# First pair of heads: key mixed and squared, and value tile's low part formed, ahead of the scans; its head sums inside its value tile

## The chip, the cores and the metric

The kernel runs on all 8 cores of one Trainium2 chip; cores 0 to 3 lie on one die, 4 to 7 on the other. The metric is the device time of one execution in microseconds (us) on the slowest core. A core has a tensor engine (PE, with its weight loads as PEld), a vector engine (DVE), a scalar engine (ACT), GpSimd (POOL) and a queue that issues transfers (SP). Each runs its own list of instructions in order and waits on semaphores for the others.

## The reference

Two layers over x of 1024 rows and 1024 columns. Only layer 0's input projection and its second head group touch the change:

```python
hn = rmsnorm(h, norm_w[0])
proj = hn @ w_in
rw = rw + (token_shift(rw) - rw) * mu
r, k, v, xw, xa = split(rw)
decay = exp(-exp(-softplus(-(w0 + tanh(xw) @ w_up)) - 0.5))
a = sigmoid(a0 + xa @ a_up)
kk = k * k_k;  kk = kk / max(sqrt(sum_head(kk * kk)), 1e-12)
k = k * (1 + (a - 1) * k_a)
o_b = rwkv7_scan(r, decay, k, v, -kk, kk * a)
```

There are 8 heads of 64 in this group (RWKV-7), which the kernel takes in 4 pairs. Behind them come the outer parts of layer 0, then layer 1 (windowed attention) and a last norm.

## The kernel before

Everything here happens in `project0`. It turns and scales the rows of x, and multiplies them by the input weights, tile by tile.

**Rows.** The 8 row tiles (128 rows each, `XR`, printed as BK) come in by 8 transfers. For each, ACT squares and sums it and takes a root (`square(t)`, lines 520 to 525), and DVE takes the reciprocal and scales the tile (`norm(t)`, lines 657 to 661). Two tiles make a quarter. PE turns the quarter's 8 column blocks (line 378), ACT keeps the high part of each (HNH, line 535) and DVE the low part (HNL, line 672). In ACT's and DVE's lists the square and the norm of the next quarter's two tiles stand behind the fourth and the eighth block.

**Weight tiles.** A tile of 128 output columns is multiplied in three products, high by high, low by high and high by low, since each float32 operand is split in two. The weights land in WR (even tiles) or A (odd tiles); WH holds the high part and WL the low part. For the first three tiles POOL makes both parts; for tiles 3 on, up to the pairs' end, ACT makes the high part (`cast(n)`, line 545) and DVE the low part (`low(n)`, line 723), and SP loads tile n+2 once tile n's low part is made. The order of tiles is: 0 the shared low-rank tile, 1 key, 2 receptance, 3 value, 4 gate of the first pair, then 5 key, 6 receptance, 7 value, 8 gate of the second pair, and so on. Tiles 0 and 1 run beside the rows, by quarters. From tile 3 on, PE takes the first half of a tile with the high parts first (line 239) and the low weights last (line 242), and the second half with all three products in turn (line 230). A tile n needs the PSUM banks of tile n-2, so PE waits until ACT has kept that tile (`tile_kept`).

**What happens for a pair.** ACT keeps the key tile in two weighted copies (`keep_shares`, lines 560 and 562), DVE adds them with a shift of one row (`mix`, line 685). PE multiplies the low-rank tile up (`low_rank`, line 446), ACT takes two sigmoids (line 587) and a scaled copy (line 591), DVE runs 8 scans (line 692), makes them relative to a chunk's middle, and ends with line 733, which releases ACT's four exponentials (lines 600 to 603). ACT squares the key (line 597), PE sums the squares over each head (`head_sums`, line 425), ACT takes the root (line 606), DVE the reciprocal (line 746), PE spreads it (line 434), and DVE scales the key and forms the scan's operands (lines 750 to 761). Functions of different kinds on ACT need a load of its tables, which stands in its list just ahead of the first of them.

For the first pair `head_sums` stands between the value tile and the gate tile in PE's list; for the others, between the two halves of the value tile.

Of the kernel before, what the change touches and what calls it, by code (L numbers as in the profile page):

```python
# [21 lines left out]
ACT = mybir.ActivationFunctionType  # L22
# [8 lines left out]
KT = D // P  # L31
TT = T // P
# [34 lines left out]
W0_PAIR = 1  # L67
# [178 lines left out]
def project0(nc, sem, chain, PS, psum, x, XR, HNH, HNL, WR, WH, WL, RAW, gk_sb, scanm, A0, RT, BK, VT, QK, GV, SG, G, GG, XB, small, ident,  # L246
# [8 lines left out]
    mixd, kmix, kk, sa = (QK[:, i // 2, i % 2, :] for i in range(4))  # L255
    nrm, cum, e2, sw = (GV[:, i, :] for i in range(4))
    e1a, sq = sw, nrm
# [52 lines left out]
    CAST_HERE = 3  # L310
    tile_bank = [PS[0:2], PS[2:4]]

    def low_part(eng, n):

        if CAST_HERE <= n < at[W0_GLOW]:
            eng.wait_ge(w_low, n - CAST_HERE + 1)
        elif n < CAST_HERE:
            eng.wait_ge(w_cast, 2 * n + 2)
        else:
            eng.wait_ge(w_cast, 2 * CAST_HERE + 2 + n - at[W0_GLOW])  # L320

    with nc.Block() as block:
# [46 lines left out]
        def _(pe):  # L369
# [36 lines left out]
            def tile(n, between=None):  # L406
                low_last = n >= CAST_HERE and n != at[W0_GLOW]
                if low_last:
                    pe.wait_ge(w_high, n - CAST_HERE + 1)
                else:  # L410
                    low_part(pe, n)
                if n >= 2:
                    pe.wait_ge(tile_kept, n - 1)
                for i in range(len(spans(W0_ORDER[n]))):
                    if i and between:
                        between()
                    last = part(n, i, low_last=low_last and i == 0)
                last.then_inc(tile_done, 1)
# [43 lines left out]
            for p in range(PAIRS):  # L462
                k, r, v = (at[W0_PAIR + 3 * p + j] for j in range(3))
                if p == 1:
                    tile(k, between=lambda: spread(0))
                    low_rank(1)
                elif p:
                    tile(k)
                tile(r)
                if p == 0:  # L470
                    pe.wait_ge(low_in, 48)
                    pe.wait_ge(xw_tanh, 1)
                    low_rank(0)
                tile(v, between=(lambda: head_sums(p)) if p else None)
                if p == 0:
                    head_sums(p)
                    tile(v + 1)
                else:
                    spread(p)
                    tile(v + 1)  # L480
                if 0 < p < PAIRS - 1:
                    low_rank(p + 1)
            def diagonal_blocks(half):
# [30 lines left out]
        def _(act):  # L514
# [14 lines left out]
            for i in range(TT // 2):  # L529
                if i == 0:  # L530
                    act.wait_ge(const_in, 16 * len(const_loads))
                for k in range(KT):
                    g = i * KT + k
                    act.wait_ge(turned, g + 1)
                    act.activation(HNH[:, k, i * 2 * P:(i + 1) * 2 * P], PS[4 + g % 4][:, 0:2 * P], ACT.Copy,
                                   scale=col("norm0", k)).then_inc(kept_high, 1)
                    if k % 4 == 3 and 2 * i + 2 + k // 4 < TT:
                        square(2 * i + 2 + k // 4)

            def cast(n):  # L540

# [26 lines left out]
            def query(j):  # L568
                keep(at[W0_GLA + j], QK[:, 0, j, tail], ACT.Copy, base=T0, scale=HEAD_SCALE)
                cast(at[W0_GLA + j] + 3)  # L570

            act.wait_ge(pad, 2)
            keep_shares(0, col("mu_x"), now_xv[:, 0:1], xw)
            cast(3)
# [2 lines left out]
            for p in range(PAIRS):  # L577
                k, r, v = (at[W0_PAIR + 3 * p + j] for j in range(3))
                if p == 0:
                    keep_shares(1, col("mu_k", p), now_kr[:, p:p + 1], kmix)  # L580
                    cast(k + 3)
                act.wait_ge(low_done, p + 1)
                for j, bias in enumerate(("w0", "a0")):
                    if p:
                        act.wait_ge(read, 2 * p - 1 + j)
                    for h in range(2):
                        ins = act.activation((sw, sa)[j][:, h * HB:(h + 1) * HB], PS[4 + 2 * j + h][:], ACT.Sigmoid,  # L587
                                             bias=col(bias, p))
                    ins.then_inc(low_kept, 1)
                act.wait_ge(low_kept, 3 * p + 2)  # L590
                act.activation(mixd, sa, ACT.Identity, scale=col("k_a", p), bias=nka[:, p:p + 1]).then_inc(low_kept, 1)
                if p:
                    cast(k - 1 + 3)
                    keep_shares(1 + 3 * p, col("mu_k", p), now_kr[:, p:p + 1], kmix)
                    cast(k + 3)
                act.wait_ge(mixed, 2 + 3 * p)
                act.activation(sq, kmix, ACT.Square, scale=col("k_k", p)).then_inc(kk_sq, 1)
                keep_shares(2 + 3 * p, col("mu_r", p), now_kr[:, PAIRS + p:PAIRS + p + 1], RT[:, p, :], base=T0)
                act.wait_ge(rel_done, p + 1)
                act.activation(G[:, p, :], G[:, p, :], ACT.Exp, scale=-DECAY)  # L600
                act.activation(e2, cum, ACT.Exp, scale=DECAY)
                act.activation(e1a, e1a, ACT.Exp, scale=-DECAY)
                act.activation(cum, cum, ACT.Exp, scale=-DECAY).then_inc(exps, 1)
                cast(r + 3)
                act.wait_ge(kk_sum, p + 1)
                act.activation(nrm[:, 0:TAIL], psum[:, 4, 0:TAIL], ACT.Sqrt).then_inc(kk_nrm, 1)
                keep_shares(3 + 3 * p, col("mu_v", p), now_xv[:, 1 + p:2 + p], VT[:, p, :])
                cast(v + 3)
                gate(4 + p)
# [45 lines left out]
        def _(dve):  # L655
# [9 lines left out]
            for i in range(TT // 2):  # L665
                if i == 0:
                    dve.wait_ge(const_in, 16 * len(const_loads))
                cols = slice(i * 2 * P, (i + 1) * 2 * P)
                for k in range(KT):
                    g = i * KT + k  # L670
                    dve.wait_ge(kept_high, g + 1)
                    dve.scalar_tensor_tensor(out=HNL[:, k, cols], in0=PS[4 + g % 4][:, 0:2 * P], scalar=col("norm0", k),  # L672
                                             in1=HNH[:, k, cols].bitcast(F), op0=ALU.mult, op1=ALU.subtract
                                             ).then_inc(kept_low, 1)
                    if k % 4 == 3 and 2 * i + 2 + k // 4 < TT:
                        norm(2 * i + 2 + k // 4)

            def link(ins):

# [43 lines left out]
                dve.tensor_tensor(WL[:, n % 2], landing(n), WH[:, n % 3].bitcast(F), ALU.subtract).then_inc(w_low, 1)  # L723

            mix(0, xw)
            for p in range(PAIRS):
                k, r, v = (at[W0_PAIR + 3 * p + j] for j in range(3))
                if p:
# [2 lines left out]
                running_sums(cum, sw)  # L731
                relative(cum, cum, G[:, p, :])
                dve.tensor_tensor(e1a, cum, sw, ALU.subtract).then_inc(rel_done, 1)
                mix(1 + 3 * p, kmix)
                low(v)
                dve.wait_ge(low_kept, 3 * p + 3)
                link(dve.tensor_tensor(BK[:, 0, p, :], kmix, mixd, ALU.mult))
                mix(2 + 3 * p, RT[:, p, :], cols=tail)
# [1436 lines left out]
```

## Time and profile before

| | |
|---|---|
| three runs | 559.87, 560.59 (median), 561.61 us |
| profiled execution | 560.34 us |
| its span, slowest core (core 6) | 558.4 us |
| spans of the 8 cores | 553.4 to 558.4 us |
| PE busy, share of the span | 510.3 us, 91% |
| DVE, ACT, POOL busy | 63%, 49%, 19% |

The span runs from the first to the last instruction of the slowest core; the execution's time is 1.9 us more than it. The page cuts the span into 40 slices of 14 us, each digit a busy share in tenths:

```profile
PE   0989499799999999999989999899999998998995
...
DVE  1753735876766699999945765455665257484462
ACT  3856672965858536541145355656654241212332
...
PEclk9999789799999999999999999999999999999998
```

PE is nearly always busy. Its clear gaps are the start, and the slices at 56 to 70 us and 98 to 112 us, where the clock that it is granted is low too. A wait elsewhere on another engine costs nothing while PE has work.

### The profile page before, as it was taken

How to read it: one execution, taken by the hardware profiler on the slowest of the kernel's cores; microseconds unless marked ns; L12 is line 12 of the kernel's file. 1: busy time of each engine (PE TensorE's matmuls, PEld its weight loads, DVE VectorE, ACT ScalarE, POOL GpSimd, SP SyncE). 2: the span in 40 equal slices, each digit the busy share in tenths (PEclk: the TensorE clock that was granted, in tenths of full speed). 3: DMA queues.
4: the chain of work that ended last, by engine and by line, in shares of the span. 5: the costliest groups of instructions: out<-in, count | busy, mean ns of one | idle time of the engine just before them, and what ended most of it. 6: DMA issues, size and time to landing. Idle time of an engine off the chain costs nothing. (4 is left out here: it accounts for less than half of the span.)

```text
span 558.4 us, 12490 instructions; the slowest of 8 cores (553.4 to 558.4 us)
## 1 busy us (share of the span) xinstructions
PE 510.3 (91%) x5216; PEld 426.4 (76%) x5216; DVE 349.8 (63%) x694; ACT 272.8 (49%) x505; POOL 103.9 (19%) x99
## 2 busy tenths in 40 slices
PE   0989499799999999999989999899999998998995
PEld 0788387578787788888879999788887653897883
DVE  1753735876766699999945765455665257484462
ACT  3856672965858536541145355656654241212332
POOL 1401000000000531431300000443412000633601
PEclk9999789799999999999999999999999999999998
DMA  7801021211412221222000000350000069478400
GB/s 226 289 2 39 9 68 54 97 38 39 114 38 76 79 75 43 74 83 75 0 7 4 4 4 5 115 192 1 1 1 1 2 199 328 117 222 236 144 1 38
DMA packets 11975, 43.84 MB, mean 78 GB/s; under 512 B 2480, under 2 KB 3600, under 8 KB 11408
## 3 DMA queue, kind: packets, MB, share of 16 engines
q1 hardware_dynamic: 11920, 43.05, 25.0%
q8 instruction: 41, 0.67, 0.5%
q14 instruction: 14, 0.11, 0.1%
HBM read 42.49 MB, written 0.52 MB: 77 GB/s over the span
## 5 line engine op out<-in xcount | busy, mean ns | idle before, releaser
L239 PE MATMUL ps<-HNH,WH 128*128 128x512 f32 (+2 forms) x208 | 68.9, 350 | 4.4 <-ACT VQ L562 4.4
L239 PE MATMUL ps<-HNL,WH 128*128 128x512 f32 (+2 forms) x208 | 67.4, 343 | 0.0
L230 PE MATMUL ps<-HNH,WH 128*128 128x512 f32 (+2 forms) x176 | 63.0, 358 | 0.3 <-DVE HNL L672 0.3
L230 PE MATMUL ps<-HNH,WL 128*128 128x512 f32 (+2 forms) x176 | 61.7, 351 | 0.0
L230 PE MATMUL ps<-HNL,WH 128*128 128x512 f32 (+2 forms) x176 | 61.5, 350 | 0.0
L239 PEld LDWEIGHTS ps<-HNH,WH 128*128 128x128 f32 x208 | 40.2, 193 | 14.3 <-issue 9.0
L242 PE MATMUL ps<-HNH,WL 128*128 128x512 f32 (+2 forms) x208 | 42.0, 346 | 7.8 <-DVE WL L723 7.8
L239 PEld LDWEIGHTS ps<-HNL,WH 128*128 128x128 f32 x208 | 40.2, 193 | 4.4
L242 PEld LDWEIGHTS ps<-HNH,WL 128*128 128x128 f32 x208 | 33.9, 195 | 12.5 <-DVE WL L723 8.2
L230 PEld LDWEIGHTS ps<-HNH,WH 128*128 128x128 f32 x176 | 34.1, 194 | 6.2 <-issue 1.6
L1469 ACT ACTIVATE VU<-ps 64x512 f32<-64x512 f32 x32 | 18.8, 586 | 39.7 <-PE ps L1226 39.7
L1173 POOL TENSOR_TENSOR KBG<-BK,G 128x256 f32<-128x256 f32 x30 | 18.4, 633 | 103.6 <-POOLq L873 82.7
L230 PEld LDWEIGHTS ps<-HNL,WH 128*128 128x128 f32 x176 | 34.0, 193 | 4.3
L230 PEld LDWEIGHTS ps<-HNH,WL 128*128 128x128 f32 x176 | 34.1, 194 | 4.0
L1394 DVE TENSOR_TENSOR VS<-VQ,ps 64x512 f32<-64x512 f32 x15 | 10.4, 692 | 31.7 <-PE ps L1226 31.7
L360 POOL TENSOR_TENSOR WL<-WR,WH 128x1024 fp32r<-128x1024 f32 x8 | 20.4, 2546 | 45.2 <-PE ps L230 39.6
L360 POOL TENSOR_TENSOR WL<-SG,WH 128x1024 fp32r<-128x1024 f32 x1 | 2.4, 2379 | 130.0 <-PE ps L230 130.0
L560 ACT ACTIVATE RAW<-ps,par 128x512 f32<-128x512 f32 (+1 forms) x22 | 14.2, 645 | 25.2 <-PE ps L230 25.2
L378 PE MATMUL ps<-ident,BK 128*128 128x128 f32 x64 | 10.8, 317 | 15.6 <-DVE BK L661 15.2
L805 DVE TENSOR_TENSOR VQ<-VQ 128x480 f32<-128x480 f32 (+14 forms) x30 | 23.8, 793 | 1.0
L1784 POOL CAST WO1H<-BK 128x1024 fp32r<-128x1024 f32 x8 | 8.5, 1062 | 73.0 <-POOLq L1552 54.4
L692 DVE TENSOR_TENSOR_SCAN GV<-scanm,GV 128x128 f32<-128x128 f32 x48 | 15.8, 402 | 9.3 <-ACT GV L587 9.2
(312 smaller groups left out, 1209.1 us busy)
## 6 DMA issues: line engine op xcount, KB each, us to landing
WR<-in_w0t SPq DMA_DIRECT2D x15, 512.0 KB, 3.7
GV<-in_w1t SPq DMA_DIRECT2D x10, 512.0 KB, 5.6
BK<-in_x SPq DMA_DIRECT2D x8, 512.0 KB, 11.8
A<-in_w0t SPq DMA_DIRECT2D x8, 512.0 KB, 3.7
WO<-in_wout SPq DMA_DIRECT2D x1, 4096.0 KB, 16.7
BK<-in_wout SPq DMA_DIRECT2D x1, 4096.0 KB, 23.2
W1B<-in_w1t SPq DMA_DIRECT2D x8, 512.0 KB, 5.2
RAW<-in_w0t SPq DMA_DIRECT2D x6, 512.0 KB, 3.7
```

The costliest lines, as they stand in the source:

```text
L230: last = pe.matmul(out, a, b, start=(k == 0 and i == 0), stop=(k == n - 1 and i == 2))
L239: pe.matmul(out, ah, b, start=(k == 0 and i == 0), stop=False)
L242: last = pe.matmul(out, lows(k)[0], highs(k)[1], start=False, stop=(k == n - 1))
L360: ins = pool.tensor_tensor(WL[:, n % 2], landing(n), WH[:, n % 3].bitcast(F), ALU.subtract)
L378: last = pe.transpose(PS[4 + g % 4][:, j * P:(j + 1) * P], XR[:, 2 * i + j, k * P:(k + 1) * P], ident[:])
L560: act.activation(RAW[:, n % 2, c0 + 1:c0 + 1 + width], bank[:, 0:width], ACT.Copy, scale=mu)
L692: ins = dve.tensor_tensor_scan(dst[:, i:i + P], scanm[:], src[:, i:i + P], 0.0, ALU.mult, ALU.add)
L805: link(dve.tensor_tensor(step[:, :, :, 0:r], step[:, :, :, 0:r], x[:, :, :, r:r + 1].to_broadcast([P, 2, NC, r]), ALU.mult))
L1173: ins = pool.tensor_tensor(KBG[d % 2][:, :, i, :], BK[:, i, :, cols(d)], G[:, :, d:d + 1].to_broadcast([P, PAIRS, C]), ALU.mult)
L1394: dve.tensor_tensor(VS[(c + 1) % 2][low], SD, by_head(BANK_S, low), ALU.add).then_inc(s["s_kept"], 1)
L1469: act.activation(dst, src, ACT.Copy).then_inc(s[done], 1)
L1784: pool.tensor_copy(high[:, k, :], raw[:, k, :]).then_inc(wo1_split, 1)
```

## The change

There are two parts.

**Rows.** A helper `following(i, k)` now says which row tiles are squared (ACT) and scaled (DVE) behind block k of quarter i. In quarter 0, tiles 2 and 3 both come behind the eighth block; they came behind the fourth and the eighth. In quarters 1 to 3 nothing moves.

**First pair.** On DVE the low part of tile 3 (value) and the mix of the key stand directly behind the first mix, ahead of the scans. On ACT the key is squared directly behind the sigmoids, ahead of the scaled copy, and the high part of tile 4 (gate) is made behind that copy; it stood ahead of the sigmoids. On PE the head sums stand between the halves of tile 3, as for the other pairs. Pairs 1 to 3 keep their order.

```diff
--- before.py
+++ after.py
@@ -310,6 +310,12 @@
     CAST_HERE = 3
     tile_bank = [PS[0:2], PS[2:4]]
 
+    def following(i, k):
+
+        if i == 0:
+            return (2, 3) if k == KT - 1 else ()
+        return (2 * i + 2 + k // 4,) if k % 4 == 3 and 2 * i + 2 + k // 4 < TT else ()
+
     def low_part(eng, n):
 
         if CAST_HERE <= n < at[W0_GLOW]:
@@ -471,13 +477,10 @@
                     pe.wait_ge(low_in, 48)
                     pe.wait_ge(xw_tanh, 1)
                     low_rank(0)
-                tile(v, between=(lambda: head_sums(p)) if p else None)
-                if p == 0:
-                    head_sums(p)
-                    tile(v + 1)
-                else:
+                tile(v, between=lambda: head_sums(p))
+                if p:
                     spread(p)
-                    tile(v + 1)
+                tile(v + 1)
                 if 0 < p < PAIRS - 1:
                     low_rank(p + 1)
             def diagonal_blocks(half):
@@ -534,8 +537,8 @@
                     act.wait_ge(turned, g + 1)
                     act.activation(HNH[:, k, i * 2 * P:(i + 1) * 2 * P], PS[4 + g % 4][:, 0:2 * P], ACT.Copy,
                                    scale=col("norm0", k)).then_inc(kept_high, 1)
-                    if k % 4 == 3 and 2 * i + 2 + k // 4 < TT:
-                        square(2 * i + 2 + k // 4)
+                    for t in following(i, k):
+                        square(t)
 
             def cast(n):
 
@@ -568,6 +571,11 @@
             def query(j):
                 keep(at[W0_GLA + j], QK[:, 0, j, tail], ACT.Copy, base=T0, scale=HEAD_SCALE)
                 cast(at[W0_GLA + j] + 3)
+
+            def squared_key(p):
+
+                act.wait_ge(mixed, 2 + 3 * p)
+                act.activation(sq, kmix, ACT.Square, scale=col("k_k", p)).then_inc(kk_sq, 1)
 
             act.wait_ge(pad, 2)
             keep_shares(0, col("mu_x"), now_xv[:, 0:1], xw)
@@ -578,7 +586,6 @@
                 k, r, v = (at[W0_PAIR + 3 * p + j] for j in range(3))
                 if p == 0:
                     keep_shares(1, col("mu_k", p), now_kr[:, p:p + 1], kmix)
-                    cast(k + 3)
                 act.wait_ge(low_done, p + 1)
                 for j, bias in enumerate(("w0", "a0")):
                     if p:
@@ -587,14 +594,17 @@
                         ins = act.activation((sw, sa)[j][:, h * HB:(h + 1) * HB], PS[4 + 2 * j + h][:], ACT.Sigmoid,
                                              bias=col(bias, p))
                     ins.then_inc(low_kept, 1)
+                if p == 0:
+                    squared_key(p)
                 act.wait_ge(low_kept, 3 * p + 2)
                 act.activation(mixd, sa, ACT.Identity, scale=col("k_a", p), bias=nka[:, p:p + 1]).then_inc(low_kept, 1)
                 if p:
                     cast(k - 1 + 3)
                     keep_shares(1 + 3 * p, col("mu_k", p), now_kr[:, p:p + 1], kmix)
                     cast(k + 3)
-                act.wait_ge(mixed, 2 + 3 * p)
-                act.activation(sq, kmix, ACT.Square, scale=col("k_k", p)).then_inc(kk_sq, 1)
+                    squared_key(p)
+                else:
+                    cast(k + 3)
                 keep_shares(2 + 3 * p, col("mu_r", p), now_kr[:, PAIRS + p:PAIRS + p + 1], RT[:, p, :], base=T0)
                 act.wait_ge(rel_done, p + 1)
                 act.activation(G[:, p, :], G[:, p, :], ACT.Exp, scale=-DECAY)
@@ -672,8 +682,8 @@
                     dve.scalar_tensor_tensor(out=HNL[:, k, cols], in0=PS[4 + g % 4][:, 0:2 * P], scalar=col("norm0", k),
                                              in1=HNH[:, k, cols].bitcast(F), op0=ALU.mult, op1=ALU.subtract
                                              ).then_inc(kept_low, 1)
-                    if k % 4 == 3 and 2 * i + 2 + k // 4 < TT:
-                        norm(2 * i + 2 + k // 4)
+                    for t in following(i, k):
+                        norm(t)
 
             def link(ins):
 
@@ -723,6 +733,8 @@
                 dve.tensor_tensor(WL[:, n % 2], landing(n), WH[:, n % 3].bitcast(F), ALU.subtract).then_inc(w_low, 1)
 
             mix(0, xw)
+            low(at[W0_PAIR + 2])
+            mix(1, kmix)
             for p in range(PAIRS):
                 k, r, v = (at[W0_PAIR + 3 * p + j] for j in range(3))
                 if p:
@@ -731,8 +743,9 @@
                 running_sums(cum, sw)
                 relative(cum, cum, G[:, p, :])
                 dve.tensor_tensor(e1a, cum, sw, ALU.subtract).then_inc(rel_done, 1)
-                mix(1 + 3 * p, kmix)
-                low(v)
+                if p:
+                    mix(1 + 3 * p, kmix)
+                    low(v)
                 dve.wait_ge(low_kept, 3 * p + 3)
                 link(dve.tensor_tensor(BK[:, 0, p, :], kmix, mixd, ALU.mult))
                 mix(2 + 3 * p, RT[:, p, :], cols=tail)
```

ACT's list at the first pair, from the last copy of the key tile to the table load ahead of the exponentials; GV is first the sigmoid, then (line 597) the squared key, VQ the key and the second sigmoid. Before:

```order
L562 ACTIVATE VQ<-ps,small 128x512
L545 ACTIVATE WH<-WR 128x1024
L587 ACT_TABLE_LOAD
L587 ACTIVATE GV<-ps,par 128x512 x2
L587 ACTIVATE VQ<-ps,par 128x512 x2
L591 ACTIVATE VQ<-VQ,small,par 128x1024
L597 ACTIVATE GV<-VQ,par 128x1024
L560 ACTIVATE RAW<-ps,par 128x258
L562 ACTIVATE RT<-ps,small 128x256
L600 ACT_TABLE_LOAD
```

The same stretch after (the line numbers are the changed file's):

```order
L565 ACTIVATE VQ<-ps,small 128x512
L594 ACT_TABLE_LOAD
L594 ACTIVATE GV<-ps,par 128x512 x2
L594 ACTIVATE VQ<-ps,par 128x512 x2
L578 ACTIVATE GV<-VQ,par 128x1024
L600 ACTIVATE VQ<-VQ,small,par 128x1024
L548 ACTIVATE WH<-WR 128x1024
L563 ACTIVATE RAW<-ps,par 128x258
L565 ACTIVATE RT<-ps,small 128x256
L610 ACT_TABLE_LOAD
```

The gate tile's cast (WH<-WR) moved from ahead of the sigmoids' table load to behind the scaled copy, and the square moved ahead of that copy. No table load was added or taken away.

DVE's list at the same place, from the first mix (SG) to the low part of tile 4 (WL<-WR). Before:

```order
L685 TENSOR_TENSOR SG<-SG,RAW 128x1024
L692 SCALAR_TENSOR_TENSOR GV<-scanm,GV 128x128 x8
L701 COPY small<-GV 128x16
L702 TENSOR_TENSOR G<-small 128x15
L703 TENSOR_TENSOR G<-G,GV 128x15
L704 TENSOR_TENSOR GV<-GV,small 128x1024
L733 TENSOR_TENSOR GV<-GV 128x1024
L685 TENSOR_TENSOR VQ<-VQ,RAW 128x1024
L723 TENSOR_TENSOR WL<-A,WH 128x1024
L737 TENSOR_TENSOR BK<-VQ 128x1024
L685 TENSOR_TENSOR RT<-RT,RAW 128x256
L723 TENSOR_TENSOR WL<-WR,WH 128x1024
```

After:

```order
L695 TENSOR_TENSOR SG<-SG,RAW 128x1024
L733 TENSOR_TENSOR WL<-A,WH 128x1024
L695 TENSOR_TENSOR VQ<-VQ,RAW 128x1024
L702 SCALAR_TENSOR_TENSOR GV<-scanm,GV 128x128 x8
L711 COPY small<-GV 128x16
L712 TENSOR_TENSOR G<-small 128x15
L713 TENSOR_TENSOR G<-G,GV 128x15
L714 TENSOR_TENSOR GV<-GV,small 128x1024
L745 TENSOR_TENSOR GV<-GV 128x1024
L750 TENSOR_TENSOR BK<-VQ 128x1024
L695 TENSOR_TENSOR RT<-RT,RAW 128x256
L733 TENSOR_TENSOR WL<-WR,WH 128x1024
```

Two instructions, the low part of tile 3 and the key's mix, moved from behind line 733 to ahead of the scans, in the other order.

DVE's list in quarter 0, from the scaling of row tile 0 on. After (before, one reciprocal and one scaling stood behind the fourth of the eight HNL rows):

```order
L669 RECIPROCAL small<-small 128x1
L671 TENSOR_SCALAR BK<-BK,small 128x1024
L669 RECIPROCAL small<-small 128x1
L671 TENSOR_SCALAR BK<-BK,small 128x1024
L682 SCALAR_TENSOR_TENSOR HNL<-ps,par,HNH 128x256 x8
L669 RECIPROCAL small<-small 128x1
L671 TENSOR_SCALAR BK<-BK,small 128x1024
L669 RECIPROCAL small<-small 128x1
L671 TENSOR_SCALAR BK<-BK,small 128x1024
L682 SCALAR_TENSOR_TENSOR HNL<-ps,par,HNH 128x256 x4
```

Both norms of the next quarter's tiles now stand together behind all eight low parts.

## Rows read from the trace of the kernel before

**Rows 1.** Windows, core 6: stretch and length; busy by engine; PEclk, DMA share, GB/s.

```profile
60.00:68.00 8.00, 0.21 (x1) 0.21 (x2) 7.79 (x15) 3.35 (x6) 0.00 (x0) 0.71 0.00 0
68.00:73.50 5.50, 5.50 (x14) 4.24 (x14) 3.24 (x4) 5.47 (x8) 0.00 (x0) 0.50 0.54 156
100.00:110.00 10.00, 7.37 (x22) 5.94 (x23) 7.70 (x8) 9.61 (x15) 0.00 (x0) 0.66 0.24 73
...
170.00:550.00 380.00, 366.90 (x4410) 309.29 (x4409) 245.53 (x523) 162.60 (x334) 93.13 (x89) 1.00 0.25 77
```

**Rows 2.** Waits of PE, core 6: total us, times, longest.

```profile
PE ps L242 <- DVE WL L723: 7.8, 1, 7.8
...
PE ps L1683 <- DVE VQ L1655: 1.7, 1, 1.7
```

**Rows 3.** Timeline of PE: start, us, instruction, [idle before, releaser].

```profile
56.08 0.47 PE L239 MATMUL ps<-HNH,WH 128*128 128x512 f32 x1 [0.30 <-ACT VQ L562]
...
78.01 0.64 PE L425 MATMUL ps<-GV,bdones 128*32 128x256 f32 x8
...
81.56 0.47 PE L239 MATMUL ps<-HNH,WH 128*128 128x512 f32 x1
...
85.29 1.98 PE L242 MATMUL ps<-HNH,WL 128*128 128x512 f32 x8
87.19 0.71 PE L434 MATMUL ps<-GV,SG 32*128 32x256 f32 x8
```

**Rows 4.** Timeline of DVE, same columns.

```profile
59.55 2.63 DVE L692 TENSOR_TENSOR_SCAN GV<-scanm,GV 128x128 f32<-128x128 f32 x8 [7.96 <-ACT GV L587]
...
65.25 1.22 DVE L685 TENSOR_TENSOR VQ<-VQ,RAW 128x1024 f32<-128x1024 f32 x1
```

**Rows 5.** Timeline of ACT, same columns.

```profile
55.83 1.05 ACT L545 ACTIVATE WH<-WR 128x1024 fp32r<-128x1024 f32 x1
...
58.20 1.26 ACT L587 ACTIVATE GV<-ps,par 128x512 f32<-128x512 f32 x2
...
60.65 1.24 ACT L591 ACTIVATE VQ<-VQ,small,par 128x1024 f32<-128x1024 f32 x1
66.51 1.15 ACT L597 ACTIVATE GV<-VQ,par 128x1024 f32<-128x1024 f32 x1 [4.62 <-DVE VQ L685]
...
68.40 1.28 ACT L600 ACT_TABLE_LOAD   x1
69.69 0.22 ACT L600 ACTIVATE G<-G 128x16 f32<-128x16 f32 x1
...
73.71 1.28 ACT L606 ACT_TABLE_LOAD   x1
78.72 0.38 ACT L606 ACTIVATE GV<-ps 128x256 f32<-128x256 f32 x1 [3.72 <-PE ps L425]
...
81.28 1.09 ACT L545 ACTIVATE WH<-WR 128x1024 fp32r<-128x1024 f32 x1
```

**Rows 6.** Timelines of PE, ACT, DVE and POOL in the row stage.

```profile
13.22 3.85 PE L378 MATMUL ps<-ident,BK 128*128 128x128 f32 x16 [13.22 <-DVE BK L661]
...
15.57 1.05 ACT L523 ACTIVATE A<-BK 128x1024 f32<-128x1024 f32 x1
...
16.94 1.55 ACT L535 ACTIVATE HNH<-ps,par 128x256 fp32r<-128x256 f32 x4
...
17.27 2.01 DVE L661 TENSOR_SCALAR BK<-BK,small 128x1024 f32<-128x1024 f32 x1
...
20.95 0.75 DVE L661 TENSOR_SCALAR BK<-BK,small 128x1024 f32<-128x1024 f32 x1
...
16.35 2.38 POOL L360 TENSOR_TENSOR WL<-A,WH 128x1024 fp32r<-128x1024 f32 x1
```

**Rows 7.** Core 5: a row of PE's timeline, then windows as in Rows 1.

```profile
28.13 1.82 PE L378 MATMUL ps<-ident,BK 128*128 128x128 f32 x8 [1.97 <-DVE BK L661]
...
28.30:31.30 3.00, 3.00 (x16) 3.00 (x16) 1.76 (x4) 2.59 (x5) 0.00 (x0) 0.51 0.02 5
```

## The prediction

> **What bounds the kernel now.** I read the page's engine totals first: PE is busy for 91% of the span, so only stretches where it stands still, or runs at its low clock, can give time back. The windows locate them [rows 1]. From 60 to 68 us PE works 0.21 us, and from 68 to 73.5 us it is busy all the time at a granted clock of 0.50, its level of 1.2 GHz instead of 2.4. From 170 to 550 us it works 366.90 of 380 us at clock 1.00. Next the waits of PE, to see who ended the stop: 7.8 us in one piece, line 242 waiting for the low part of the value tile's weights, DVE line 723 [rows 2]. Then the timelines, for why that low part is late. DVE stood idle for 7.96 us until 59.55, then ran the scans, and reached the key's mix only at 65.25 [rows 4]; the low part comes behind it. So a piece of work that needed neither the sigmoids nor the scans was queued behind both, beside an idle DVE. ACT in turn waited 4.62 us for the same mix before it could square the key [rows 5], and that square stood ahead of the receptance copies and the exponentials.
>
> **Part 1, DVE.** The low part of tile 3 and the key's mix, 1.22 us each (the mix by its row, the low part taken as the same form) [rows 4], go into the 7.96 us of idle. Their cover is 7.96 against 2.44 us; the low part's weights were there before PE's first half began, and the mix needs the key's copies, which end at 55.9 (ACT's next row starts at 55.83, and its rows overlap by about 0.1 [rows 5]). So the scans are not pushed back, and PE's 7.8 us wait goes. The move also lets SP issue tile 5's load some 15 us earlier, into an otherwise empty queue (DMA share 0.00 from 60 to 68 us [rows 1]); I count it as nothing, since that load was not waited for.
>
> **Part 2, ACT up to the exponentials.** The cast of tile 4 stood from 55.83 and, with the table load, put the sigmoids at 58.20 [rows 5]. Without the cast the load starts as the last copy ends, at 55.94 (55.83 and the overlap), and takes 1.29 (68.40 to 69.69 [rows 5]): sigmoids at 57.25, 0.95 earlier. DVE's scans follow at 59.55 - 0.95 = 58.60 and line 733 ends at 65.3 - 0.95 = 64.4. On ACT: sigmoids 2.45 (58.20 to 60.65), to 59.7; square about 1.05 when it follows directly, to 60.7; scaled copy 1.2, to 61.9; cast 1.0, to 62.8; receptance copies 0.8 (66.51 to 68.40 less the square), to 63.6; table load 1.29, to 64.9. That is behind 64.4, so ACT, not DVE, now times the exponentials: 64.9 against 69.69.
>
> **Part 3, what is late next.** From the first exponential to the next table load ACT takes 73.71 - 69.69 = 4.02, that load 1.29, and root plus value copies 81.28 - 78.72 = 2.56, with 0.1 for the last one's end [rows 5]. The root then waits for nothing, if the head sums are there: 64.9 + 4.02 + 1.29 + 2.66 = 72.9. PE, from 56.08 [rows 3]: high half 3.73 (81.56 to 85.29), low weights 1.90 (to 87.19), to 61.7; the square is ready at 60.7, so the head sums start at once. Head sums and gate tile take 3.55 together (78.01 to 81.56), and the second half is 24 products at 3.73/16 = 0.233, 5.6 us. Sum: 56.08 + 3.73 + 1.90 + 3.55 + 5.6 = 70.9. Tile 5 needs the banks of tile 3, that is the end of ACT's value copies, so it starts at 72.9, not at 70.9: a new wait of 2.0 us for ACT. It started at 81.56. The gain is 81.56 - 72.9 = **8.65 us**. Tile 4's low part (DVE near 67) and tile 5's cast (68.9) come in time. From there on every instruction has the same predecessors as before, so the stretch up to 110 us, with its own low clock [rows 1], and all that follows shift as a whole. Within the 8.65, 5.8 is idle time and 2.9 is what the 5.5 us and more at half clock cost.
>
> One page bears on the loads. By the Trainium skill (ScalarE: Activation LUTs, What ACT_TABLE_LOAD costs) a switch of tables costs about 2.66 us, the load and a drain. Here 68.40 to 69.69 is load and next instruction, 1.29, so the trace does not show that drain; by the page the three loads would put tile 5 up to 4.1 us later, at 77.0.
>
> **Part 4, rows.** On core 6 the third scaling on DVE took 2.01 us instead of 0.75, beside POOL's line 360, which ran from 16.35 to 18.73 [rows 6]. Now ACT keeps blocks 4 to 7 as they are turned (last turn at 17.07) until 17.5, and the two squares with their roots take 1.37 each (15.57 to 16.94): 18.9 and 20.3. Reciprocal and scaling of tile 3 then end at 20.3 + 0.2 + 0.75 + a little = 21.3, against 20.95 + 0.75 = 21.7. PE's next turns start **0.4 us** earlier. The bounds: the 1.26 us of the slow scaling on one side (-1.3), and one square that moves onto the path on the other (+1.4); the two act together here, and I take -0.4. On a core whose third scaling had started ahead of POOL's instruction, the same sum gives a loss of about 0.5 instead. The rule behind it stands in the Trainium skill (SBUF — State Buffer, two separate sides): the port pair that DVE and POOL share is an exclusive lock, whoever starts first has it for the whole instruction. The 2.01 us here agree.
>
> **The clock.** A new stop of 2.0 us could bring the low clock back. On core 6 the 1.7 us stop at line 1683 [rows 2] lies in the stretch from 170 us with clock 1.00 [rows 1]. On core 5 a stop of 1.97 us was followed by 3 us at 0.51 [rows 7]: a loss of 3.0 x 0.5 = 1.5 us. The new stop is of that second size. Each core would fall or not by itself, and the slowest of eight counts, so I take +1.5 on a slow core, less 0.3 because that need not be the very slowest one: +1.2. Bounds: 0 and 2.9, what the fall at 68 us cost. By the Trainium skill (TensorE: Matmul & The Clock Gate, HAM oscillation) an idle gap must be longer than this one to throttle the engine; by that rule the term is 0.
>
> **Sum.** From the profiled execution's own time: 560.34 - 8.65 - 0.4 + 1.2 = **552.5 us**. It lies 0.25 below the median of the runs shown, which changes nothing.
>
> **Rivals.**
> *The clock holds on all slow cores.* For it: the 1.7 us stop did nothing. Against it: core 5. 560.34 - 9.05 = 551.3.
> *ACT is later than I sum.* Its chain from 55.94 to 72.9 is unbroken, 17 us with no slack; 0.1 lost at each of some fifteen instructions, or rows that cost their upper bound instead of gaining, add 1.5 to 2: 554.3. By the page's drain it would be 552.5 + 4.1 = 556.6, in the same case at its end. Against it: each length is a row of the same instruction in the same order.
> *The wait is only passed on.* If the pairs behind were held by something that this change doesn't move (a load timed from the start), the gain would end there: about 559 to 560.5, no change. Against it: each load's issue hangs on the low part two tiles ahead, and shifts.
> *Slower.* The stretch behind runs at clock 1.00 for 380 us. With PE denser between 60 and 73 us on all cores, the chip could grant less in what follows. It decides from the point where the mean clock there falls below (380 - 9)/380 = 0.976; at 0.97 the 366.90 us of work would take 11 us more, 562.5. Nothing in the profile speaks for it; PE is already busy at 97% there. The Trainium skill (TensorE: Matmul & The Clock Gate, the peak-current limiter in Part 1) says that dense matmuls on three cores of a die bring all to 13/16; eight cores at 1.00 do not agree.
>
> **How the numbers follow.** Forecast 0.50 (own range 551.7 to 553.7); clock holds 0.25; ACT later 0.17; passed on 0.05; slower 0.03. The range for 8 in 10 takes in the first two and most of the third: 550.5 to 555.0. About 0.3%, 1.7 us, is what a measurement of this kernel can tell from no change. Faster by more than that: 0.92 (the first three). Within it 0.05, slower 0.03.
>
> **What would show it.** Right: PE's 7.8 us wait for line 723's low part is gone; scans start 0.9 to 1 us earlier relative to PE's first half of tile 3; head sums wait for nothing; one wait of 1.7 to 2.4 us for ACT's value copies ahead of tile 5, which starts 16.8 us behind tile 3 instead of 25.5; clock 1.00 up to that wait, and on some cores 0.50 behind it; core 6's turns of quarter 1 near 21.3. The pattern from tile 5 on has the same lengths. Wrong: a wait of PE for the head sums' square or for tile 4's low part, a table load more on ACT, a stop of over 3 us, or the end less than 5 us earlier though tile 5 started 8 us earlier.

## The result, and the profile after

| | before | after |
|---|---|---|
| time, median (range), 4 executions each | 560.93 (559.87 to 561.61) us | 552.75 (552.34 to 553.25) us |
| ratio after to before | | 0.9856, 95% interval 0.9837 to 0.9875 |
| profiled execution; its span | 560.34; 558.4 us | 553.16; 551.4 us |
| PE busy | 510.3 us, 91% | 508.6 us, 92% |

By the medians the change made the kernel 8.2 us faster, 1.4% by the ratio. The forecast was 552.5 us.

In the experiments below some cores of a die, mostly in pairs, ran for long stretches at a lower granted clock (0.81 in e4's profile) in many executions of several kernels, the one before among them; those times are left out, which leaves one of e2 and one of e4, and of e4's profile only the four cores that were undisturbed at the first pair are read.

The slowest core of the profile after is core 7. The clearest reading is again PE's waits. Columns: total, times, longest, in us.

```profile
PE ps L384 <- DVE BK L671: 16.2, 4, 13.9
PE ps L239 <- ACT VQ L565: 6.5, 3, 4.1
PE ps L1696 <- DVE VQ L1668: 1.7, 1, 1.7
```

The 7.8 us for the value tile's low part, first of [rows 2], is gone from the list. The wait for ACT's copies counted two pieces before; it has a third, which the timeline of PE shows, at 73.28. (Columns here and in all timelines: start, us, instruction, idle before and what ended it.)

```profile
56.36 0.47 PE L239 MATMUL ps<-HNH,WH 128*128 128x512 f32 x1 [0.30 <-ACT VQ L565]
60.09 1.98 PE L242 MATMUL ps<-HNH,WL 128*128 128x512 f32 x8
62.00 0.64 PE L431 MATMUL ps<-GV,bdones 128*32 128x256 f32 x8
70.06 1.12 PE L242 MATMUL ps<-HNH,WL 128*128 128x256 f32 x8
73.28 0.47 PE L239 MATMUL ps<-HNH,WH 128*128 128x512 f32 x1 [2.10 <-ACT VQ L565]
95.98 0.76 PE L239 MATMUL ps<-HNH,WH 128*128 128x512 f32 x1 [4.08 <-ACT VQ L565]
```

Tile 3 starts at 56.36 and runs through: high half, low weights at 60.09, head sums at 62.00 with no wait, second half, gate tile. Tile 5 starts at 73.28, that is 16.92 us behind tile 3; in [rows 3] it was 81.56 - 56.08 = 25.48. The difference is 8.56 us. Core 6 is the upper end: over the eight cores before the distance was 24.5 to 25.5 us, since the low clock behind the stop cost them differently, and after it is 16.9 on all eight, so it shrank by 7.6 to 8.6 us. DVE and ACT between them, same core:

```profile
51.90 1.22 DVE L733 TENSOR_TENSOR WL<-A,WH 128x1024 fp32r<-128x1024 f32 x1
56.25 1.23 DVE L695 TENSOR_TENSOR VQ<-VQ,RAW 128x1024 f32<-128x1024 f32 x1 [3.13 <-ACT VQ L565]
58.89 2.64 DVE L702 TENSOR_TENSOR_SCAN GV<-scanm,GV 128x128 f32<-128x128 f32 x8 [1.41 <-ACT GV L594]
```

```profile
57.53 1.27 ACT L594 ACTIVATE GV<-ps,par 128x512 f32<-128x512 f32 x2
59.83 1.17 ACT L578 ACTIVATE GV<-VQ,par 128x1024 f32<-128x1024 f32 x1
...
63.82 1.28 ACT L610 ACT_TABLE_LOAD   x1
65.11 0.22 ACT L610 ACTIVATE G<-G 128x16 f32<-128x16 f32 x1
...
69.14 1.28 ACT L616 ACT_TABLE_LOAD   x1
70.43 0.39 ACT L616 ACTIVATE GV<-ps 128x256 f32<-128x256 f32 x1
70.71 0.68 ACT L563 ACTIVATE RAW<-ps,par 128x512 f32<-128x512 f32 x1
```

The low part sits at 51.90 in DVE's idle time, and even with the mix there are 1.41 us to spare ahead of the scans. ACT has no gap from 57.53 on, and its root (70.43) and value copies (70.71) are what PE now waits for.

The windows of core 7, and for comparison two rows of PE's timeline and one window of core 0 (a window: stretch and length; busy by engine; granted clock, DMA share, GB/s):

```profile
60.00:68.00 8.00, 8.00 (x42) 6.03 (x41) 7.31 (x13) 7.97 (x10) 0.00 (x0) 1.00 0.01 2
...
74.30:77.60 3.30, 3.30 (x9) 2.53 (x9) 0.00 (x0) 1.47 (x2) 0.00 (x0) 0.51 0.51 159
95.00:102.00 7.00, 6.02 (x15) 4.78 (x16) 6.12 (x6) 6.61 (x10) 0.00 (x0) 0.54 0.27 77
```

```profile
72.28 0.47 PE L239 MATMUL ps<-HNH,WH 128*128 128x512 f32 x1 [2.10 <-ACT VQ L565]
93.38 0.76 PE L239 MATMUL ps<-HNH,WH 128*128 128x512 f32 x1 [4.09 <-ACT VQ L565]
74.30:77.60 3.30, 3.30 (x16) 2.73 (x15) 0.00 (x0) 0.47 (x2) 0.00 (x0) 1.00 0.42 148
```

From 60 to 68 us PE works all 8.00 us where it worked 0.21 [rows 1]. Behind the new stop core 7's clock fell to 0.51 and it did 9 products where core 0, with a stop of the same 2.10 us and clock 1.00, did 16. On all eight cores the distance from tile 5's start to the next stop's end (95.98 - 73.28 on core 7, 93.38 - 72.28 on core 0) says which had which: 21.1 us on cores 0, 2, 3 and 6, and 22.7 us on cores 1, 4, 5 and 7. So the fall costs 1.6 us. The four cores where it fell are also the four slowest (spans 550.2 to 551.4 against 548.8 to 549.4).

From the end of the second stop to the end of the span took 453.1 to 455.8 us on the eight cores before and 454.6 to 455.6 after: behind the pair the kernel is the same, only earlier.

### The profile page after: what moved, and what is told of

Its sections match the earlier page's. It is cut to its first block and busy times, and to the rows that moved or that the text cites. A ratio compares the mean times of both kernels' runs of the same rounds, so it can differ in the third digit from the quotient of the medians.

```text
span 551.4 us, 12490 instructions; the slowest of 8 cores (548.8 to 551.4 us)
## 1 busy us (share of the span) xinstructions
PE 508.6 (92%) x5216; PEld 425.4 (77%) x5216; DVE 349.1 (63%) x694; ACT 273.1 (50%) x505; POOL 103.9 (19%) x99
## 5 line engine op out<-in xcount | busy, mean ns | idle before, releaser
L230 PE MATMUL ps<-HNH,WL 128*128 128x512 f32 (+2 forms) x176 | 61.2, 348 | 0.0
L239 PEld LDWEIGHTS ps<-HNH,WH 128*128 128x128 f32 x208 | 40.8, 196 | 16.4 <-issue 10.9
L242 PE MATMUL ps<-HNH,WL 128*128 128x512 f32 (+2 forms) x208 | 40.3, 336 | 0.0
L1482 ACT ACTIVATE VU<-ps 64x512 f32<-64x512 f32 x32 | 18.8, 586 | 39.7 <-PE ps L1239 39.7
L230 PEld LDWEIGHTS ps<-HNL,WH 128*128 128x128 f32 x176 | 33.7, 191 | 4.2
L230 PEld LDWEIGHTS ps<-HNH,WL 128*128 128x128 f32 x176 | 33.7, 192 | 3.9
L242 PEld LDWEIGHTS ps<-HNH,WL 128*128 128x128 f32 x208 | 32.9, 189 | 4.1
L384 PEld LDWEIGHTS ps<-ident,BK 128*128 128x128 f32 x64 | 8.1, 159 | 18.6 <-issue 13.8
```

The costliest lines, as they stand in the source:

```text
L230: last = pe.matmul(out, a, b, start=(k == 0 and i == 0), stop=(k == n - 1 and i == 2))
L239: pe.matmul(out, ah, b, start=(k == 0 and i == 0), stop=False)
L242: last = pe.matmul(out, lows(k)[0], highs(k)[1], start=False, stop=(k == n - 1))
L384: last = pe.transpose(PS[4 + g % 4][:, j * P:(j + 1) * P], XR[:, 2 * i + j, k * P:(k + 1) * P], ident[:])
L1482: act.activation(dst, src, ACT.Copy).then_inc(s[done], 1)
```

## The experiments

The readings in the table are from each kernel's profile, over its cores. "Tile 3 to 5" is from the start of the value tile to that of the second pair's key tile on PE; "stop" is PE's idle time ahead of tile 5; "clock fell" counts the cores where the clock fell behind tile 5's start: the distance from there to the end of the next stop, the same work in the first six kernels, is then 22.5 to 22.7 us and not 21.1. In e6 and e7 that stop is gone, and the distance to the third low-rank product (line 452) is read instead, 35.3 and not 33.7.

| kernel | time us | tile 3 to 5 | stop | clock fell |
|---|---|---|---|---|
| changed kernel | 552.75 | 16.9 | 2.1 | 4 of 8 |
| e1 pair part only | 552.29 | 16.9 | 2.1 | 3 of 8 |
| e3 DVE's part only | 554.18 | 17.5 | 2.7 | 8 of 8 |
| e4 ACT's list put back | 552.62 (one) | 17.5 | 1.2 and 1.4 | 0 of 4 |
| e9 head sums behind the tile | 553.03 | 16.9 | 2.1 | 5 of 8 |
| e5 value tile kept ahead of the root | 549.99 | 15.2 | 0.4 | 0 of 8 |
| e6 the same idea at the second pair | 549.73 | 16.9 | 2.1 | 6 of 8 |
| e7 e5 and e6 together | 545.15 | 15.2 | 0.4 | 0 of 8 |

**e1, the pair's part alone.** The two lines that put tiles 2 and 3 together are taken out of the changed kernel:

```diff
     def following(i, k):
 
-        if i == 0:
-            return (2, 3) if k == KT - 1 else ()
         return (2 * i + 2 + k // 4,) if k % 4 == 3 and 2 * i + 2 + k // 4 < TT else ()
```

> The changed kernel with its rows part undone (row tiles 2 and 3 squared and scaled behind the fourth and the eighth block again); the first pair as changed. Theory: the gain of 8.65 us in PE's stop belongs to the pair's part alone, and the rows part is worth 0.4 us on the cores where the third scaling runs beside POOL's instruction. So 0 to 1 us slower than the changed kernel, about 553.2, ratio to before 0.986 to 0.988; tile 5 starts 16.9 us behind tile 3 as in the changed kernel; the turns of quarter 1 start 7.7 us behind those of quarter 0 on some cores and 8.5 to 9.7 on others. Rival (the rows part carries much of the gain, by bringing the whole start forward): 555 or more.

Measured: 552.29 us (552.11 to 552.83), ratio 0.9853 (0.9834 to 0.9873), not to be told from the changed kernel's 0.9856. The gain that the times can show is in the pair's part; the 0.4 us of the rows part (e2) is smaller than their spread. It came out 0.5 us faster, not up to 1 us slower as I expected; the four executions of either kernel spread over 0.7 and 0.9 us, and the clock falls on other cores in each, so 0.5 us is no difference.

**e2, the rows part alone.** The kernel before, with `following` as in the change and nothing else.

> The kernel before with the rows part alone. Theory: the turns of quarter 1 start 8.1 us behind those of quarter 0 on every core; ratio 0.998 to 1.000, about 560.3. PE's 7.8 us stop for line 723's low part stays. Rival 1 (a square moves onto the path): 561.5 to 562. Rival 2 (the rows part carries much of the gain): under 558.

The one time is 558.78 us, against 560.07 to 561.04 for the kernel before on that chip, so the time alone settles little. The trace settles more. From the first turn to the low-rank product (line 446 before, 452 here) took 40.6 us on most cores without the rows part (e1, e3), 41.7 and 42.2 on two of those sixteen cores and 39.7 on two. With it (this kernel and the changed one) it took 40.0 to 40.7 on all sixteen, 40.2 on most; in e5, e6 and e7, which have the rows part too, up to 41.0. PE's turns, on the slowest core of this kernel:

```profile
13.01 3.86 PE L384 MATMUL ps<-ident,BK 128*128 128x128 f32 x16 [13.01 <-DVE BK L667]
21.15 1.09 PE L384 MATMUL ps<-ident,BK 128*128 128x128 f32 x8 [0.65 <-DVE BK L667]
```

The second turns come 8.14 us behind the first. On core 6 before, whose first turns are in [rows 6], it was 8.54, and over the eight cores 7.7 to 9.7. PE's 7.8 us wait is still there. So the part gains 0.4 us on a common core, 1.5 to 2.0 on the unlucky ones, and loses 0.5 where the third scaling had been ahead of POOL (it took 0.75 us on cores 1 and 4 before, and POOL's instruction 2.8 instead of 2.4). Both rivals fall by the trace.

**e3, DVE's part alone.** Of the change only this, on the kernel before:

```diff
             mix(0, xw)
+            low(at[W0_PAIR + 2])
+            mix(1, kmix)
...
-                mix(1 + 3 * p, kmix)
-                low(v)
+                if p:
+                    mix(1 + 3 * p, kmix)
+                    low(v)
```

> Of the whole change only DVE's part: low part of tile 3 and the key's mix ahead of the scans. ACT's list, PE's list and the rows as before. Theory: ACT's exponentials then start when line 733 ends, near 65.4 us of the old profile, tile 5 at 65.4 + 4.02 + 1.29 + 2.66 = 73.4 instead of 72.9; so 0.5 us behind the changed kernel plus what the rows part is worth, near 553.5, ratio 0.986 to 0.990; PE stops about 2.0 us less 0.6 for the head sums that now come behind the tile plus 0.5, that is near 2 us, ahead of tile 5. Rival (the three edits are needed together, since ACT's square and cast stand in the way): at most half the gain, 556 or more.

Measured: 554.18 us (552.79 to 554.93), ratio 0.9883 (0.9852 to 0.9913); tile 3 to 5 in 17.5 us. DVE's two moves alone remove 8.0 of the 8.56 us; no kernel has only one of the two, so their shares are not separated. On its slowest core ACT's exponentials wait for line 743, which is line 733 of the kernel before:

```profile
64.89 0.22 ACT L608 ACTIVATE G<-G 128x16 f32<-128x16 f32 x1 [0.41 <-DVE GV L743]
```

and PE's stop is the longer one:

```profile
73.05 0.47 PE L239 MATMUL ps<-HNH,WH 128*128 128x512 f32 x1 [2.70 <-ACT VQ L566]
```

I expected a stop of near 2 us and got 2.7: the head sums stand ahead of the stop in either place, so they take nothing off it. With 2.7 us the clock fell on all eight cores. This kernel is 1.4 us behind the changed one: 0.55 is the later start of tile 5, 0.4 the rows part that it lacks. The fall is no part of it on the slowest core, which had it in the changed kernel too; the 0.5 that is left is within the spread of the four times (552.79 to 554.93). Rival (edits needed together): fallen.

**e4, ACT's list put back.** In the changed kernel the cast stands ahead of the sigmoids again, and the square behind the scaled copy:

```diff
                 if p == 0:
                     keep_shares(1, col("mu_k", p), now_kr[:, p:p + 1], kmix)
+                    cast(k + 3)
                 act.wait_ge(low_done, p + 1)
...
-                if p == 0:
-                    squared_key(p)
...
-                    squared_key(p)
-                else:
-                    cast(k + 3)
+                squared_key(p)
```

> The changed kernel with ACT's list of the first pair put back (cast of tile 4 ahead of the sigmoids, square behind the scaled copy); DVE, PE and rows as changed. Theory: sigmoids 0.95 us later, exponentials 0.5 us later, tile 5 starts 17.4 us behind tile 3 instead of 16.9, stop 2.6 instead of 2.1; 0.5 us slower than the changed kernel, and as the stop is longer the low clock behind it comes on more cores: 553 to 554. PE might also wait up to 1.2 us for the square ahead of the head sums (square ends near 62.9 of the old profile, PE is there at 61.7); that is eaten up by the stop that follows. Rival (ACT's order is what made the gain): 556 or more.

The one time is 552.62 us. PE's waits on core 5:

```profile
61.84 0.64 PE L431 MATMUL ps<-GV,bdones 128*32 128x256 f32 x8 [1.20 <-ACT GV L578]
72.40 0.47 PE L239 MATMUL ps<-HNH,WH 128*128 128x512 f32 x1 [1.38 <-ACT VQ L565]
```

Tile 5 starts 17.47 us behind tile 3, as expected. But the idle time comes in two pieces, 1.20 and 1.38, and not as one of 2.6. On the four cores that can be read (0, 1, 4 and 5) the clock did not fall (21.1 us from tile 5 to the next stop's end). The expectation that it would come down on more cores was not borne out: split, 2.6 us cost no clock on four cores; in one piece (e3), 2.7 us cost it on all eight. Four cores of one execution are few: with the odds of a 2.1 us stop, 18 of 32 in all the kernels that have it, four in a row would hold about once in 27 times (an estimate). So ACT's reordering is worth 0.55 us of tile 5's start, and by making one stop out of two it may give back up to 1.6; the one time shows no difference.

**e9, head sums behind the value tile.** The changed kernel with PE's part undone:

```diff
-                tile(v, between=lambda: head_sums(p))
-                if p:
+                tile(v, between=(lambda: head_sums(p)) if p else None)
+                if p == 0:
+                    head_sums(p)
+                    tile(v + 1)
+                else:
                     spread(p)
-                tile(v + 1)
+                    tile(v + 1)
```

> The changed kernel with PE's part undone: the first pair's head sums stand behind the value tile again. DVE, ACT and rows as changed. Theory: the root's table load ends at 70.1 of the old profile's time, the head sums behind the tile end near 68.5, so nothing waits for them: tile 5 starts 16.9 us behind tile 3, stop 2.1 us, time as the changed kernel within 0.5: 552.3 to 553.3. Rival (their place inside the tile carries a part of the gain): 0.6 us slower or more, and the root waits for them.

Measured: 553.03 us (552.62 to 553.83), tile 3 to 5 in 16.9 us, stop 2.12 to 2.16. Theory holds: once the square is early, the place of the head sums is worth nothing here.

**e5, what PE waits for made early.** The first pair's value tile is kept ahead of the root, and tile 5's low part is made ahead of the reciprocal:

```diff
+                if p == 0:
+                    keep_shares(3 + 3 * p, col("mu_v", p), now_xv[:, 1 + p:2 + p], VT[:, p, :])
                 act.wait_ge(kk_sum, p + 1)
                 act.activation(nrm[:, 0:TAIL], psum[:, 4, 0:TAIL], ACT.Sqrt).then_inc(kk_nrm, 1)
-                keep_shares(3 + 3 * p, col("mu_v", p), now_xv[:, 1 + p:2 + p], VT[:, p, :])
+                if p:
+                    keep_shares(3 + 3 * p, col("mu_v", p), now_xv[:, 1 + p:2 + p], VT[:, p, :])
...
+                if p == 0:
+                    low(v + 2)
                 dve.wait_ge(kk_nrm, p + 1)
...
-                if p + 1 < PAIRS:
+                if 0 < p < PAIRS - 1:
                     low(v + 2)
```

> The changed kernel, and for the first pair ACT keeps the value tile ahead of the root (its table load and the root come behind), and DVE makes tile 5's low part ahead of the reciprocal. It takes away what PE waits for ahead of tile 5. Theory: the value copies start where the root's table load stood, 1.28 + 0.28 us earlier; the stop ahead of tile 5 shrinks from 2.1 to about 0.5 us, tile 5 starts 15.3 us behind tile 3 instead of 16.9, and with so short a stop no core's clock falls there. From 552.75: 1.6 for the stop, and 0.5 to 1.6 for the clock on the slowest core: 549.6 to 550.7. Rival 1 (the clock falls there for another reason than the stop): 551.1 and half of the cores at 0.50 near 74 us still. Rival 2 (the reciprocal, now 2.3 us later, holds up the spread): a new stop ahead of line 440 and 551 or more.

Measured: 549.99 us (549.24 to 554.5, four of five under 550.2), ratio 0.9798 (0.9741 to 0.9854). Stop 0.4 us, tile 3 to 5 in 15.2 us, and the clock fell on no core. ACT's rows on core 0 show the copies where the table load stood, and the root behind them:

```profile
67.65 1.04 ACT L548 ACTIVATE WH<-A 128x1024 fp32r<-128x1024 f32 x1
68.59 0.67 ACT L563 ACTIVATE RAW<-ps,par 128x512 f32<-128x512 f32 x1
...
71.01 1.28 ACT L618 ACT_TABLE_LOAD   x1
72.31 0.38 ACT L618 ACTIVATE GV<-ps 128x256 f32<-128x256 f32 x1
```

2.8 us less than the changed kernel: 1.7 from the stop. About 1 is left for the clock, of the 1.6 that a fall costs on a core, and for a later stop (line 1696 of the changed kernel), which is 1.37 us here and 1.72 there. Both rivals fall: the clock at that place hangs on the stop, and the later root delays nobody (PE waits nowhere else before the second pair's stop).

**e6, the same idea at the second pair.** PE's largest stop left is the 4.08 us ahead of the second pair's value tile. Against the changed kernel:

```diff
+                if p == 1:
+                    act.activation(small[:, 36:37], eps, ACT.Sigmoid)
+                    act.wait_ge(kk_scaled, p)
+                    keep_shares(1 + 3 * p, col("mu_k", p), now_kr[:, p:p + 1], kmix)
+                    cast(k - 1 + 3)
                 act.wait_ge(low_done, p + 1)
...
                 if p:
                     low(r)
+                if p == 1:
+                    mix(1 + 3 * p, kmix)
+                    low(v)
...
-                if p:
+                if p > 1:
                     spread(p)
                 tile(v + 1)
+                if p == 1:
+                    spread(p)
```

At pair 1 the same calls are left out of their old places.

> The changed kernel with the same kind of edit at the second pair, where PE stops 4.08 us ahead of the value tile for ACT's key copies: ACT keeps the key tile and casts the value tile ahead of the sigmoids (a one-column sigmoid first, so that the table load falls into ACT's idle time), DVE mixes the key and makes the value tile's low part ahead of the scans, PE spreads behind the gate tile. Theory: the 4.08 us stop goes, and with it the low clock behind it (some 5.8 us at half on core 7, 2.9 us); about 1.4 us comes back as a stop for the scaled key ahead of the next low-rank product. From 552.75: 5.6 less, 547.2. Rival (the work only queues elsewhere: PE stands for the square or for the reciprocal as long as it stood before): 551 or more, with a new stop of 3 to 4 us behind the value tile.

Measured: 549.73 us (549.34 to 549.84), ratio 0.9779 (0.9716 to 0.9843): 3.0 us less than the changed kernel, not 5.6. The mechanism is as expected. The 4.08 us stop is gone, and one wait of 1.5 us ahead of the third low-rank product has come:

```profile
107.52 1.99 PE L452 MATMUL ps<-SG,VQ 64*128 64x512 f32 x8 [1.49 <-DVE VQ L774]
```

The traces show where the other 2.6 us went. From tile 5 to the third low-rank product this kernel takes 35.3 us on its slowest core (2), and the changed one 40.8 on its own (7): 5.5 us less, as expected. From there to the end of the span it takes 439.9 us, and the changed kernel 437.3; on the eight cores 436.3 to 439.9 against 436.7 to 437.5. The rows of core 2 behind 458 us:

```profile
461.07 1.09 PE L1707 MATMUL ps<-ident,VQ 128*128 128x128 f32 x8 [1.72 <-DVE VQ L1679]
...
490.81 2.05 PE L1754 MATMUL ps<-VQ,W1B 128*128 128x128 f32 x16 [2.10 <-DMA W1B<-in_w1t]
458.00:472.00 14.00, 11.88 (x50) 8.79 (x49) 7.60 (x17) 5.25 (x16) 4.01 (x3) 0.88 0.34 114
```

The stop of 1.72 us at line 1707 is the one of line 1696 after and of line 1683 in [rows 2]. On all eight cores of each of six kernels (before, changed, e1, e2, e3, e9) the clock stayed at 1.00 around it; here it fell on five of eight, to 0.88 over these 14 us, about 1.7 us lost. The wait for a weight load at line 1754, 2.1 us here where core 7 after had two of at most 0.6, makes up about the rest. Why the same stop cost the clock here is open. So the size of the local gain was right, and what missed is that all behind it would only shift.

**e7, both.** The edits of e5 and e6 together.

> Both edits together on the changed kernel (value tile kept ahead of the root at the first pair; key kept and value tile cast ahead of the sigmoids at the second). Theory: the gains lie in stops one behind the other on PE, so they add: 550.2 - 5.6 = 544.6. Rival (they overlap, since the second stop would take over what the first gave): 547.

Measured: 545.15 us (544.39 to 545.69), ratio 0.9699 (0.9657 to 0.9741), 0.5 us from the sum of my two expectations. It beats both kernels, 7.6 us under the changed one. From 70 to 112 us, on its slowest core, PE works 40.10 of 42 us at clock 1.00:

```profile
70.00:112.00 42.00, 40.10 (x215) 30.78 (x214) 34.17 (x41) 34.32 (x46) 0.00 (x0) 1.00 0.24 70
```

The gains measured one by one are 2.8 and 3.0, together they gave 7.6. The fall behind tile 5, which e6 has on six of eight cores and e7 on none, is already in e5's 2.8 and can't be counted twice. What is new against e6 is the late stop: it is 1.37 us here, as in e5, and the clock stayed at 1.00 behind it on all eight cores, where e6 lost about 1.7 us on five. That is near the 1.8; whether the shorter stop kept the clock, or chance did, no run separates.

## Why the prediction was right, point by point

- *What bounds the stretch.* Right. DVE's two moves alone removed 8.0 us (e3), and the rest of the kernel shifted, but for the clock (below).
- *Part 2, ACT up to the exponentials.* Expected relative to tile 3's start: scans 2.5 us behind it (3.5 before), exponentials 8.8. Measured 58.89 - 56.36 = 2.53 and 65.11 - 56.36 = 8.75. ACT, not DVE, times the exponentials, as said; with the old ACT list it is DVE (e3's row at 64.89).
- *Part 3, the next wait.* Expected a new stop of 2.0 us for ACT's value copies and tile 5 at 16.8 us; measured 2.10 and 16.92. The gain was 8.65 by the sum and 8.56 by the trace. The head sums waited for nothing. Giving that new stop its own size mattered more than the gain itself: a sum that had let the 7.8 us and all the low clock go would have been 2 us too low, and 3.6 on a core where the clock falls again.
- *Part 1, the earlier load.* Tile 5's weights were issued at 53.15 instead of about 67.8 and nobody felt it. Right as costed.
- *Page on table loads* (the Trainium skill, ScalarE: Activation LUTs, What ACT_TABLE_LOAD costs). The drain of about 1.4 us behind a load did not appear: 69.14 load, 70.43 the root, 1.29 us apart, with ACT busy on both sides. The sum by rows was the one that held.
- *Part 4, rows.* Expected -0.4 us on a common core and turns 8.1 us apart; measured 8.0 to 8.15 on the eight cores of e2 and of the changed kernel. Core 6's second turns stood at 21.93 and not near 21.3, as its first ones began 0.6 us later than before. One thing in the row stage was not in the sum: in the profiled execution after, the clock fell near 22 to 27 us on cores 4 and 6. Core 4 came to its low-rank product 0.5 us later than the others for it, core 6 did not.
- *The clock.* The term was +1.2 between 0 and 2.9. Per core it measured 1.6 where I had 1.5, and it fell on 18 of 32 cores with a stop of 2.1 us (changed kernel, e1, e6, e9). The rule that I had put against it (the Trainium skill, TensorE: Matmul & The Clock Gate, HAM oscillation), by which so short a gap costs no clock, did not hold here; rows of one core with a stop of the same size forecast better. The row that the sum had set against them, the 1.7 us stop at line 1683 that cost no clock, was weaker than it looked: in e6 the same stop cost it on five of eight cores.
- *The rivals.* "The clock holds on all slow cores" would have been 551.3; it did not hold on the four slowest, though it held on four others with the same stop. "ACT is later", "passed on" and "slower" did not come: from 110 us on, the clock in the page's slices reads 9 up to the last slice, as before.
- *How near the number came.* Forecast 552.5, measured 552.75. That the two agree to 0.25 us is in part luck. The three terms as measured on the slowest cores are -8.56, -0.4 and +1.6; they would give 553.0, and the profiled executions differ by 7.2 us, the medians by 8.2. The +1.2 was a mean of "falls" and "holds" and not a size that any core could show.
- *What the prediction did not see.* That a stop in two pieces may keep the clock (four cores of e4), so that the ACT edit may have a price of its own beside its 0.55 us. And its sentence that all behind tile 5 shifts as a whole holds for the instructions, not for the clock behind the 4.08 us stop, which was low for 5.0 us of PE's work on the slowest core before and for 5.4 on the slowest core after. With another kernel (e6) it failed at the stop of line 1707 too.

## What to carry to other kernels

Work that needs none of what stands ahead of it in an engine's list belongs where the engine is idle; the gain is then not the wait that goes but the distance to the next one, so sum every engine's chain up to the next common point and ask which is late there. A stop of PE has two prices, its length and the clock behind it, and the second can differ from core to core and from kernel to kernel for the same stop: read it on every core, and look at the stops far behind the edit too. Where a stop can't be removed whole, its length in one piece is worth measuring, and reordering the engine behind it by a table load and an operation (e5) can be worth more than the idle time shows.

## What the runs showed of the hardware

- Ahead of tile 5, a PE stop of 0.4 us (e5, e7) cost no clock on 16 cores, one of 2.1 us (changed kernel, e1, e6, e9) cost it on 18 of 32, one of 2.7 us (e3) on 8 of 8, and two of 1.2 and 1.4 us, 9 us of work apart (e4), on none of 4. A fall there cost 1.4 to 1.6 us.
- Length alone does not decide it: the stop of 1.72 us near 465 us cost no clock on 48 cores of six kernels, and cost it on 5 of 8 in e6.
- DVE's scaling of 128x1024 took 0.75 us alone and 2.01 us beside a POOL instruction that began first [rows 6]. Moving it behind brought the lengths of the row stage closer together, 40.0 to 40.7 us (e2, changed kernel; 41.0 at most in e5 to e7) instead of 39.7 to 42.2.
- A table load on ACT cost 1.28 us, and the next instruction began 1.29 or 1.30 us after it did, in [rows 5], after (63.82, 69.14) and in e5 (71.01).
